# First token group loaded whole ahead of the weights, and the next group's norm moved up in ACT's and DVE's order

### What is the reference?

```python
def rmsnorm(x, g):
    xf = x.astype(jnp.float32)
    y = xf * lax.rsqrt(jnp.mean(xf * xf, axis=-1, keepdims=True) + EPS)
    return (y * g.astype(jnp.float32)).astype(x.dtype)

def half_swiglu(x, g, w_in, w_out):      # D_MODEL 1024, D_FF 2816
    h = rmsnorm(x, g)
    gate, up = jnp.split(h @ w_in, 2, axis=-1)
    return x + 0.5 * ((jax.nn.silu(gate) * up) @ w_out)
```

### What was edited?

Group 0 is loaded whole, in four transfers of two feature chunks each, ahead of the first weight block; before, its halves by tokens came in two transfers each, with a weight block after each half. Its norm uses the same `feed`, `tick` and `drain` as the other groups, so the separate functions for halves go, and the first block runs once over 448 tokens, chunk by chunk (`mix`). `gate_multi` can leave its Silu and multiply to a later call (`post=False`). The products of group 1 are now issued ahead of the Silu and multiply of block 1; the squares of group 2 come ahead of group 1's matmuls; and the products of group 2 come ahead of block 3 over group 1.

```diff
@@ -309,8 +309,6 @@
     pend = {i: [] for i in range(8)}
     rX = [[R("X%d_%d" % (g, k)) for k in range(KC)] for g in range(NG)]
     rh = [[R("h%d_%d" % (g, k)) for k in range(KC)] for g in range(NG)]
-    rx0 = [[R("x0%d_%d" % (t, k)) for k in range(KC)] for t in range(2)]
-    rh0 = [[R("h0%d_%d" % (t, k)) for k in range(KC)] for t in range(2)]
     r_ring = [R("ring%d" % i) for i in range(NSLOT)]
     r_c = R("consts")
     r_pw = R("pw")
@@ -370,18 +368,9 @@
 
     P.dma("sp", lambda: nc.sync.dma_start(out=cv_[:], in_=colv), w=[r_c])
 
-    HW_ = GW // 2
-
-    def load_x0(th):
-        for hf in range(2):
-            P.dma("pool", lambda th=th, hf=hf: nc.gpsimd.dma_start(
-                out=X[0][:, 4 * hf:4 * hf + 4, HW_ * th:HW_ * th + HW_], in_=xin[:, 0, 4 * hf:4 * hf + 4, HW_ * th:HW_ * th + HW_]),
-                w=rx0[th][4 * hf:4 * hf + 4])
-
-    def load_x(g):
-        for hf in range(2):
-            P.dma("pool", lambda g=g, hf=hf: nc.gpsimd.dma_start(out=X[g][:, 4 * hf:4 * hf + 4, :], in_=xin[:, g, 4 * hf:4 * hf + 4, :]),
-                  w=rX[g][4 * hf:4 * hf + 4])
+    def load_x(g, k):
+        for a in range(0, KC, k):
+            P.dma("pool", lambda g=g, a=a: nc.gpsimd.dma_start(out=X[g][:, a:a + k, :], in_=xin[:, g, a:a + k, :]), w=rX[g][a:a + k])
 
     busy = [False] * NSLOT
     st = {"next": 0, "lim": 0}
@@ -410,14 +399,12 @@
         st["lim"] = n
         pump()
 
-    load_x0(0)
-    pump_to(1)
-    load_x0(1)
+    load_x(0, 2)
     pump_to(2)
-    load_x(1)
+    load_x(1, 4)
     pump_to(4)
     for g in range(2, NG):
-        load_x(g)
+        load_x(g, 4)
     pump_to(5)
     P.dve(lambda: V.memset(cb[:, 0, :], 1.0 / D), w=[r_cb])
     P.dve(lambda: V.memset(cb[:, 1, :], 0.0), w=[r_cb])
@@ -497,27 +484,31 @@
                 P.dma("pool", lambda a=a, z=z, b=b, j0=js[0]: nc.gpsimd.dma_start(
                     out=Wo[b][:, a:z, :], in_=wo_src[:, j0 + a:j0 + z, :], max_dma_last_dim=8192), w=[r_Wo[b]], extra=guard)
 
-        def gate_multi(items, g, part=None):
+        def gate_multi(items, g, mix=False, post=True):
             need_h(key, g)
-            o_, n = (0, ns[g]) if part is None else (HW_ * part, HW_)
-            rhg = [[rh[g][kc]] for kc in range(KC)]
-            if which == 1 and g == 0:
-                rhg = [[rh0[t_][kc] for t_ in ((0, 1) if part is None else (part,))] for kc in range(KC)]
+            n = ns[g]
             bks = [(nb(FB), nb(FB)) for _ in items]
+            mix = mix or len(items) > 1
             order = [(kc, x, half) for kc in range(KC) for x in range(len(items)) for half in range(2)]
-            if len(items) == 1 and part is None:
+            if not mix:
                 order = [(kc, 0, half) for half in range(2) for kc in range(KC)]
             for kc, x, half in order:
                 w, rw = blk(blk0 + items[x][0])
                 P.pe(lambda: T.matmul(ps[:, bks[x][half], 0:n], lhsT=w[:, kc, 128 * half:128 * half + 128],
-                                      rhs=hT[:, kc, c0s[g] + o_:c0s[g] + o_ + n], start=(kc == 0), stop=(kc == KC - 1)),
-                     r=rw + rhg[kc], w=[bank[bks[x][half]]], sig=(kc == KC - 1 and (half == 1 or len(order) == 2 * KC)))
+                                      rhs=hT[:, kc, c0s[g]:c0s[g] + n], start=(kc == 0), stop=(kc == KC - 1)),
+                     r=rw + [rh[g][kc]], w=[bank[bks[x][half]]], sig=(kc == KC - 1 and (half == 1 or not mix)))
+            if not post:
+                return lambda: gate_post(items, g, bks)
+            gate_post(items, g, bks)
+
+        def gate_post(items, g, bks):
+            n = ns[g]
             for x, (j, jj) in enumerate(items):
                 bg, bu = bks[x]
                 i = cnt["sl"] % 3
                 cnt["sl"] += 1
                 P.act(lambda: S.activation(out=slt[i][:, 0:n], in_=ps[:, bg, 0:n], func=AF.Silu), r=[bank[bg]], w=[r_sl[i]])
-                P.dve(lambda: V.tensor_tensor(out=Abuf[:, jj, c0s[g] + o_:c0s[g] + o_ + n], in0=ps[:, bu, 0:n], in1=slt[i][:, 0:n],
+                P.dve(lambda: V.tensor_tensor(out=Abuf[:, jj, c0s[g]:c0s[g] + n], in0=ps[:, bu, 0:n], in1=slt[i][:, 0:n],
                                               op=ALU.mult), r=[bank[bu], r_sl[i]], w=[r_A[jj][g]], extra=guard)
 
         def gate_up(j, jj, g):
@@ -530,20 +521,23 @@
                 norm_sq("n1", g, kc, 0, GW, C_G1, True)
 
         def first_pass1():
-            gate_multi([(0, 0)], 0, 0)
-            gate_multi([(0, 0)], 0, 1)
-            gate_multi([(1, 1)], 0)
+            feed(0)
+            tick(0)
+            drain(8)
+            gate_multi([(0, 0)], 0, True)
             feed(1)
+            post = gate_multi([(1, 1)], 0, post=False)
             tick(0)
+            drain(8)
+            post()
             gate_multi([(2, 2)], 0)
-            drain(8)
+            feed(2)
             gate_multi([(0, 0), (1, 1)], 1)
             gate_multi([(2, 2)], 1)
-            feed(2)
             gate_multi([(3, 3)], 0)
             tick(0)
+            drain(8)
             gate_multi([(3, 3)], 1)
-            drain(8)
             for g in range(2, NG):
                 if g + 1 < NG:
                     feed(g + 1)
@@ -564,7 +558,7 @@
                     P.pe(lambda: T.matmul(ps[:, bk, 0:n], lhsT=Wo[b][:, jj, 128 * m:128 * m + 128],
                                           rhs=Abuf[:, jj, c0s[g]:c0s[g] + n], start=(jj == 0), stop=(jj == len(js) - 1)),
                          r=[r_Wo[b], r_A[jj][g]], w=[bank[bk]], sig=(jj == len(js) - 1))
-                rx_ = [rX[g][m]] + ([rx0[0][m], rx0[1][m]] if which == 1 and g == 0 and qi == 0 else [])
+                rx_ = [rX[g][m]]
                 P.dve(lambda: V.scalar_tensor_tensor(out=X[g][:, m, lo[g]:lo[g] + n], in0=ps[:, bk, 0:n], scalar=0.5,
                                                      in1=X[g][:, m, lo[g]:lo[g] + n], op0=ALU.mult, op1=ALU.add),
                       r=[bank[bk]] + rx_, w=rx_)
@@ -612,30 +606,6 @@
     full = [0] * NG
     fn = [GW] * NG
     first = {}
-
-    def first_norm(th):
-        lo = HW_ * th
-        for kc in range(KC):
-            P.act(lambda: S.activation(out=sqx[kc][:, lo:lo + HW_], in_=X[0][:, kc, lo:lo + HW_], func=AF.Square),
-                  r=[rx0[th][kc]], w=[r_sqx[kc]])
-            P.pe(lambda: T.matmul(ps[:, 7, lo:lo + HW_], lhsT=cb[:, 0, :], rhs=sqx[kc][:, lo:lo + HW_], start=(kc == 0),
-                                  stop=(kc == KC - 1)), r=[r_sqx[kc], r_cb], w=[bank[7]])
-        P.act(lambda: S.activation(out=rst[th][:, 0:HW_], in_=ps[:, 7, lo:lo + HW_], func=AF.Ln, bias=cv_[:, C_EPS:C_EPS + 1]),
-              r=[bank[7], r_c], w=[r_rst[th]])
-        P.act(lambda: S.activation(out=rst[th][:, 0:HW_], in_=rst[th][:, 0:HW_], func=AF.Exp, scale=-0.5), r=[r_rst[th]], w=[r_rst[th]])
-
-    def first_h(th):
-        lo = HW_ * th
-        for kc in range(KC):
-            P.dve(lambda: V.scalar_tensor_tensor(
-                out=hT[:, kc, lo:lo + HW_], in0=X[0][:, kc, lo:lo + HW_], scalar=cv_[:, C_G1 + kc:C_G1 + kc + 1],
-                in1=rst[th][:, 0:HW_], op0=ALU.mult, op1=ALU.mult), r=[rx0[th][kc], r_rst[th], r_c], w=[rh0[th][kc]])
-
-    first_norm(0)
-    first_h(0)
-    first_norm(1)
-    first_h(1)
-    h_done[("n1", 0)] = True
 
     ffn(1, 0, C0, full, fn, "n1", wo1, C_G2, "n2", 4, True, False, ())
```

### Where does the old version spend its time?

One profiled execution on the slowest core, in us unless ns is written; L12 is line 12 of the kernel. 1 busy time (PEld: TensorE's weight loads), 2 busy tenths in 40 slices (PEclk: granted clock), 3 DMA queues, 4 the chain that ended last, 5 costly groups with the idle time before them and its releaser, 6 DMA issues.

```text
span 1476.6 us, 23995 instructions; the slowest of 8 cores (1467.9 to 1476.6 us)
## 1 busy us (share of the span) xinstructions
PE 1437.0 (97%) x8341; PEld 790.1 (54%) x8341; DVE 621.7 (42%) x1200; ACT 393.1 (27%) x651; POOL 138.1 (9%) x214
## 2 busy tenths in 40 slices
PE   5999999999999999998999999999999999999998
PEld 2455555555555455554776555555555555555554
DVE  2445225323522485555666344474262262243235
ACT  5530110111011355556555222343101101101110
POOL 2000000000000045561000000000000000000000
PEclk9899999999999999999999999999999999999999
DMA  9732230231011241215111731205304104200014
GB/s 225 167 61 52 39 62 15 37 63 30 1 29 29 79 200 26 23 29 83 27 30 30 204 83 29 79 16 101 72 15 72 30 15 71 44 1 1 1 35 201
DMA packets 43957, 88.86 MB, mean 60 GB/s; under 512 B 25504, under 2 KB 27168, under 8 KB 42560
## 3 DMA queue, kind: packets, MB, share of 16 engines
q0 software_dynamic: 18128, 57.32, 21.3%
q1 hardware_dynamic: 25712, 30.01, 6.1%
HBM read 114.97 MB, written 18.38 MB: 90 GB/s over the span
## 4 chain that ended last, share of the span: by engine, by line
PE 92%; POOL 2%; issue 2%; DVE 2%; ACT 1%; DMA 1%; DVEq 0%; POOLq 0%; ACTq 0%
PE ps L512 44%; PE ps L564 21%; PE ps L1029 4%; PE ps L1096 4%; PE ps L1080 4%; PE ps L1075 4%; PE ps L856 3%; PE ps L1039 2%; PE ps L988 2%; PE ps L947 1%; PE ps L453 1%; PE ps L792 1%; DMA X<-xin 1%; DVE hT L467 1%; PE ps L1016 0%
## 5 line engine op out<-in xcount | busy, mean ns | idle before, releaser
L512 PE MATMUL ps<-hT,ring 128*128 128x448 bf16 (+2 forms) x3536 | 656.0, 349 | 6.0 <-DVE hT L467 6.0
L512 PEld LDWEIGHTS ps<-hT,ring 128*128 128x128 bf16 x3536 | 348.0, 98 | 311.8 <-issue 12.4
L520 DVE TENSOR_TENSOR Abuf<-ps,sl 128x448 bf16<-128x448 f32 (+2 forms) x221 | 134.2, 609 | 499.4 <-PE ps L512 459.2
L564 PE MATMUL ps<-Abuf,Wo 128*128 128x448 bf16 (+1 forms) x1760 | 330.9, 347 | 0.0
L519 ACT ACTIVATE sl<-ps 128x448 bf16<-128x448 f32 (+2 forms) x221 | 116.8, 531 | 740.6 <-PE ps L512 738.6
L564 PEld LDWEIGHTS ps<-Abuf,Wo 128*128 128x128 bf16 x1760 | 172.2, 98 | 151.0
L568 DVE SCALAR_TENSOR_TENSOR X<-ps,X 128x448 f32<-128x448 f32 (+1 forms) x320 | 195.3, 611 | 115.9 <-PE ps L564 114.0
L397 POOL DMA_DIRECT2D ring<-wst x71 | 38.0, 537 | 947.0 <-PE ps L512 625.7
L467 DVE SCALAR_TENSOR_TENSOR hT<-X,colv,rstd 128x448 bf16<-128x448 f32 (+1 forms) x112 | 72.5, 675 | 15.4 <-ACT rstd L464 14.7
L856 PE MATMUL ps<-hT,ring 128*128 128x448 bf16 (+1 forms) x320 | 63.8, 348 | 4.4 <-DVE ya L835 2.5
L1029 PE MATMUL ps<-hT,ring 128*128 128x448 bf16 (+1 forms) x320 | 65.1, 347 | 2.3 <-ACT tg L1031 2.3
(11 more groups left out here) (108 smaller groups left out, 848.7 us busy)
## 6 DMA issues: line engine op xcount, KB each, us to landing
ring<-wst POOLq DMA_DIRECT2D x63, 512.0 KB, 5.2
Wo<-wo POOLq DMA_DIRECT2D x12, 768.0 KB, 8.9
xsp<-X SPq DMA_DIRECT2D x5, 1792.0 KB, 5.7
X<-xsp SPq DMA_DIRECT2D x5, 1792.0 KB, 18.0
X<-xin POOLq DMA_DIRECT2D x8, 896.0 KB, 30.3
y_out<-X SPq DMA_DIRECT2D x6, 896.0 KB, 3.6
ring<-wst POOLq DMA_DIRECT2D x8, 384.0 KB, 8.0
Wo<-wo POOLq DMA_DIRECT2D x4, 512.0 KB, 5.2
```

Source lines behind the costliest of these rows:

```text
L512: P.pe(lambda: T.matmul(ps[:, bks[x][half], 0:n], lhsT=w[:, kc, 128 * half:128 * half + 128], rhs=hT[:, kc, c0s[g] + o_:c0s[g] + o_ + n], ...
L520: P.dve(lambda: V.tensor_tensor(out=Abuf[:, jj, c0s[g] + o_:c0s[g] + o_ + n], in0=ps[:, bu, 0:n], in1=slt[i][:, 0:n], op=ALU.mult), r=[ban ...
L564: P.pe(lambda: T.matmul(ps[:, bk, 0:n], lhsT=Wo[b][:, jj, 128 * m:128 * m + 128], rhs=Abuf[:, jj, c0s[g]:c0s[g] + n], start=(jj == 0), sto ...
```

### How long did it take before?

| | before |
|---|---|
| time, median of 3 runs (lowest to highest) | 1475.67 us (1475.35 to 1476.4) |
| profiled execution: its time, span of the slowest core (core 6) | 1477.62 us, 1476.6 us |
| spans of the 8 cores | 1467.9 to 1476.6 us |
| PE (TensorE matmul) busy | 1437.0 us, 97% of the span, 8341 matmuls |
| DVE busy, ACT busy | 621.7 us (42%), 393.1 us (27%) |
| idle of PE before the gate and up matmuls (L512), put down to the products into hT (L467) | 6.0 us |
| granted TensorE clock of core 6, mean over the span | 0.993 of full speed |

### What happened to the run time?

New time over old: 0.9945, so faster.

The changed kernel takes 1467.47 us, against 1475.59 us for the kernel before beside it: a ratio of 0.9945, 95% interval 0.9933 to 0.9956, or 8.1 us less. In some executions of either kernel the cores of one die ran at a lower clock and the time was longer: the medians in this document are over all executions, one of 1542.93 us among the five of the changed kernel, the ratios over the others alone. The profiled execution took 1467.47 us; its slowest core is core 5 with 1466.3 us (before: core 6 with 1476.6 us). On these two cores the busy time of TensorE falls from 1437.0 to 1433.1 us, though it does the same multiplications (in 24 matmuls fewer, as group 0 no longer comes in halves): some of its matmuls have become shorter.

The account below looks back on a forecast made before the run. TensorE was taken to bound the kernel from about 80 us, with waits for inputs and norms before. Waits 4, clock 4 and start 1.5 sum to 9.5 us: 1475.7 - 9.5 = 1466.2, or 1466 us, range 1461 to 1471 (8 in 10).

Parts of the forecast that it names:

- Where the gain lies: Before about 80 us, where TensorE waits for inputs and norms: what the first 67 us save should reach the end whole.
- The two waits, 4 us saved: TensorE's waits for products into hT, ahead of groups 1 and 2: 6.0 us in all, of which 4 us saved.
- The remainder: Wait left after the change: about 1.5 us ahead of group 1, for block 1's bank, and 0.5 us before group 2.
- The clock, 4 us: Slow matmuls behind both waits, 64 and 32: 4.8 us excess from the clock at half, 4 counted as gain.
- The start, 1.5 us for group 0 whole: Kernel start: group 0 whole normed some 2.5 us earlier, but limited by group 1's arrival, so 1.5 us counted.
- The reason given for the limit: At the start, group 1's arrival limits its norm, so 1.5 us is counted of some 2.5 us.
- the sum: Total predicted gain: 1.5 us for the start, 4 for the waits, 4 for the clock, 9.5 us in all.
- The other side: Whole load delays first gate matmuls, group 1 arrives late, block 1's bank wait drops the clock: 1479 us; slower, chance 0.03.

### Why was the prediction right in the main, and which terms were not?

**The main cause.** The gain comes from the order alone, and most of it, 6.9 of 8.3 us (from Exp of group 1 to the start of group 3's norm), at two places: DVE made the products of the next group's norm behind a multiply, which waited for a Silu and its table load, while TensorE stood idle for them, 3.0 us each time, and ran slowly afterwards. With only the order changed and group 0 still loaded in halves, the kernel took 1466.53 us, ratio 0.9943; the whole change gave 1467.47 us, ratio 0.9945; with group 0 whole and the old order it took 1473.47 us, ratio 0.999. At the start of group 3's norm the order alone gains 8.3 us of the 8.3 us that the change gains (mean over the cores, 64.95 to 56.66 us). Of the two places the second, ahead of group 2, was also tested by itself: with its products alone moved up the kernel took 1471.22 us, ratio 0.9972.

**Where the gain lies: right.** The prediction said that TensorE waits only in the first 67 us or so and that what is saved there reaches the end whole. The lead of 8.3 us there is 7.9 us in the spans and 8.1 us in the time.

**The two waits, 4 us saved: right.** On the slowest cores they fell from 6.0 to 1.6 us, so 4.4. The remainder was put at 2.0 us, with 1.5 ahead of group 1 for the bank that block 1's late Silu holds. That bank cost 0.27 us, behind 0.65 us for the first product; ahead of group 2 it is 0.66 us where 0.5 was left.

**The clock, 4 us: too large.** The prediction put the slow matmuls behind the two waits at 4.8 us and counted 4 of it as gain. The mechanism was right. With nothing moved and 14 matmuls of no use put into each wait, the kernel became 2.7 us faster, by the trace and by the ratio of times (1472.39 us, 0.9982). The granted clock of core 6 of the kernel before is 0.50 of 2.4 GHz from 58.1 to 64.0 us, behind a wait of 2.97 us. The Trainium skill, "TensorE: Matmul & The Clock Gate", section "Part 1: The HAM clock gate", says that an idle engine is held at 1.2 GHz until it has been active, and, of the start of a kernel, that the number of matmuls this slows varies from run to run. The trace agrees with the first where the clock fell, but behind the same wait core 2 kept 1.00; and what varies in these runs is the loss behind waits within the kernel, by core and by run. The size failed because the prediction read the slow matmuls off one core, the slowest, which lost 4.6 us to them (13.95 and 9.10 us where the filled kernel has 12.27 and 6.21). By core the loss went from 1.3 to 4.6 us, with a mean of 2.7, and it is not tied to a core: in the run with group 0 whole and the old order core 6, the slowest before, lost only 1.4 us (13.64 and 6.21 us), and core 1 had the longest two (13.95 and 9.12 us).

**The start, 1.5 us for group 0 whole: wrong in place.** Alone it gives 1.3 us at the start of group 3's norm; on top of the order it gives none (both kernels get there at 56.66 us). The reason given for the limit, that group 1 arrives late, does not hold in the changed kernel: on none of the 8 cores do its squares wait for a transfer. Block 0 starts 1.8 us earlier, but slowly: 17 matmuls in 6.00 us, then 17 in 2.90 (core 5). With TensorE kept busy ahead of block 0 group 3's norm starts 1.0 us earlier, so the slow start costs this much of the lead. Data comes close to being the limit there: block 2 over group 0 waits 0.25 to 0.49 us for its weights on seven cores, and group 1's squares 0.33 us on one. The rest is read from the trace only and was not tested by itself: block 0's Silu covers the whole group and comes at its end, and group 1's squares stand behind it.

**What the sum left out.** With the order alone, the squares of group 1, issued ahead of block 1's Silu, bring group 1's Ln 1.7 us forward, and its Exp, which then waits 0.39 us for Ln, 1.4 us (32.57 to 31.14 us). In the changed kernel Exp starts at 31.14 us too. This 1.4 us stands where the sum had 1.5 us for the load, so that this term came out near the number was luck. The account of the 8.3 us, for the order alone and for the whole change, is thus 1.4 up to Exp of group 1, 2.7 for the clock, and 4.2, the rest, for the waiting itself; the prediction had 9.5 from 1.5, 4 and 4, and erred mainly by the clock.

**The other side.** It was that group 1 would arrive late and the new wait for block 1's bank would lower the clock again, which was put at 1479 us (the sum given for it, 1475.7 and 4 more, makes 1479.7). The wait is 0.27 us, and no slow matmuls follow it.

### What carries over to other kernels?

When an engine waits for a short chain of work (here Exp, then products), look at what stands ahead of that work in the order of the engines that do it: work whose result nobody is waiting for yet can come later, as long as the buffer that it frees isn't needed first. Price a wait together with the slow matmuls behind it, and take the latter over all cores rather than from the slowest, which has drawn the most. Loading the first data earlier pays only as far as the next stage on every engine can follow; read the start of the next norm, not the start of the first matmul.

### What was not expected of the hardware?

The same wait did not always cost the same clock. Before the change every core waited 2.97 or 2.98 us ahead of group 2. On cores 2, 4 and 5 the 32 matmuls behind it took 6.21 us, on the other five 7.49 to 9.10 us. After waits of 0.65 us none of the 8 cores showed slow matmuls. The windows of the kernel before, for core 6 and then core 2 (length, PE busy with its instructions, granted clock, DMA share, GB/s):

```profile
core 6: us, PE busy (x), PEclk, DMA share, GB/s
58.10:64.00 5.90, 5.90 (x17) 0.50 0.72 109
...
core 2: us, PE busy (x), PEclk, DMA share, GB/s
57.80:63.70 5.90, 5.90 (x32) 1.00 0.69 106
```

In 5.90 us core 6 did 17 matmuls at 0.50, that is 1.2 GHz, and core 2 did 32 at 1.00.

At the start of the kernel the granted clock in the records does not show this. The windows of the changed kernel, core 5, block 0 and then block 1:

```profile
18.10:24.10 6.00, 6.00 (x17) 1.00 1.00 301
24.20:27.10 2.90, 2.90 (x17) 1.00 1.07 185
```

Both say 1.00, yet the same number of matmuls takes twice as long in the first, and block 0 becomes faster when TensorE is kept busy ahead of it (18 matmuls in 4.60 us on core 7 of that run). There the length of the matmuls tells the rate, and the recorded clock doesn't. Why the record says 1.00 there was not settled.
